# One inference step of a hybrid attention and state-space layer: z products moved between other products, a reordered middle, and a split end of the last matrix product

## The chip, the cores and the metric

The kernel runs on all 8 cores of one Trainium2 chip. Each core handles 64 tokens of the prompt and the 8 new tokens of one decoded sequence, 72 columns in all. No core waits for another. The time is that of the slowest core in device microseconds, as the median of several executions.

## The reference

One decoder layer is computed, in float32, for a prompt of 512 tokens and for 8 sequences with 8 new tokens each and 2048 cached ones:

```
h = rmsnorm(x);  q_lat, kv_lat, k_pe, z, xbc, dt = split(h @ w_in)
q = rmsnorm(q_lat) @ w_uq;  q_abs = q_nope @ w_uk     # w_uk: key weights
c = rmsnorm(kv_lat);  attention of q_abs, q_pe over c, k_pe (and the paged cache);  @ w_uv
conv of xbc with 4 taps, silu;  chunked state-space scan;  y * silu(z), grouped rmsnorm
x += concat(o_attn, o_ssm) @ w_out
x += relu(rmsnorm(x) @ w_up) ** 2 @ w_down;  y = rmsnorm(x)
```

Outputs are y, the new latents and rotated keys, the new states and the last columns of the convolution's input.

## The kernel before

**Precision.** Most products are made of float32 operands that are cut into a rounded part (high, `...H`, `whi`, `uhi`) and a remainder (low, `...L`, `wlo`, `low`). ScalarE makes the high part with a copy, VectorE the low part with a subtraction, and TensorE runs three products: high-high, high-low and low-high. Some small products run in full float32; each of these stands in the trace as two matmul records. The z products are such.

**Order.** There is no planner. Each engine has its list written out by hand, and semaphores with names tie the lists together: a later wait of an engine holds back all that follows it there.

**First part.** The projections for every prompt token are made in blocks, `window(0)` to `window(8)`: eight K tiles (`window_tile(g, k)`) of six matmuls each, into one pair of PSUM banks. `gemm_done` counts finished blocks. With the ninth the region of `xh` and `xl` is free: SP then fills four late slots there (L334), and GpSimd gathers the paged cache (L427, L429). The projections for the core's own columns (q, C and z) come through `stream`, whose weights lie in seven slots of two blocks each. The four z blocks (L1310) write columns of bank 0. VectorE scales z by the row norm (L1022), and ScalarE applies SiLU.

**Middle.** `absorb(g)` multiplies four heads of q by the key weights into banks 6 and 7 (L1354); ScalarE evacuates them (`absorbed`), VectorE makes the low part (`absorbed_low`). `to_tokens(n)` turns a block of the convolution's output (L1348) in pair 2, and `natural(n)` on ScalarE (L564) empties that pair: each `to_tokens` waits for the `natural` of the one before. `prompt_scores(i)` makes the scores of two heads in seven matmuls (L1457 to L1461), `prompt_max`, `prompt_exp`, `inverse_sum` and `normalised` the softmax. The state-space products lie between. `turned_probabilities` and `probabilities_low` cut the turned probabilities in two parts. `turn(q)` and `seq_scores(q)` turn the cache and make its scores; `turned(q)` empties the turned block, on ScalarE for even q and on VectorE for odd q.

**The stream.** Units j of 128 x 1024 weights: 8 for `w_out`, 32 for `w_up`, 32 for `w_down`. SP loads two units in one chunk as soon as `blocks_done` says that TensorE has used up the slot. `unit_high(j)` on ScalarE (L497) and `low(j)` on VectorE (L1086) split them, and TensorE multiplies (L1331 to L1335) into bank 2 (left 512 columns of the result) and bank 3 (right 512).

**The end.** For the last matrix product, units k = 0 to 29 run both halves in turn; then come units 30 and 31 for the left half and after that for the right half. `scaled_residual` adds each half (L1163), ScalarE squares it with a sum (L746), VectorE multiplies by the final gain; after the sum, root and reciprocal, ScalarE and VectorE scale one half each, and two transfers store y.

## Time and profile before

| | |
|---|---|
| median of 3 runs | 260.23 us (260.0 to 265.83) |
| the profiled execution | 260.42 us |
| its span, slowest core (7) | 258.4 us |
| spans of the other cores | 253.7 to 256.8 us |
| busy on core 7 | TensorE 244.5, VectorE 205.2, ScalarE 161.7, GpSimd 39.4 us |
| chain that ended last | TensorE 64%, VectorE 16%, transfers 9%, ScalarE 6% |
| bytes moved | 56.74 MB, mean 220 GB/s |

The span runs from the first to the last instruction of core 7, and 2.0 us of the execution's time lie around it. Matmul ends are modelled, so neighbouring records overlap: the distance between starts is the cost of one. Idle time ahead of an instruction stands in square brackets with what ended it.

### The profile page before, as it was taken

How to read it: one execution, taken by the hardware profiler on the slowest of the kernel's cores; microseconds unless marked ns; L12 is line 12 of the kernel's file. 1: busy time of each engine (PE TensorE's matmuls, PEld its weight loads, DVE VectorE, ACT ScalarE, POOL GpSimd, SP SyncE). 2: the span in 40 equal slices, each digit the busy share in tenths (PEclk: the TensorE clock that was granted, in tenths of full speed). 3: DMA queues.
4: the chain of work that ended last, by engine and by line, in shares of the span. 5: the costliest groups of instructions: out<-in, count | busy, mean ns of one | idle time of the engine just before them, and what ended most of it. 6: DMA issues, size and time to landing. Idle time of an engine off the chain costs nothing.

```text
span 258.4 us, 4018 instructions; the slowest of 8 cores (253.7 to 258.4 us)
## 1 busy us (share of the span) xinstructions
PE 244.5 (95%) x1542; PEld 188.7 (73%) x1542; DVE 205.2 (79%) x306; ACT 161.7 (63%) x248; POOL 39.4 (15%) x62
## 2 busy tenths in 40 slices
PE   7699999999999999997999999999999999999890
PEld 3399999989999998875987866656666666665460
DVE  0498579999999299566986887999999988877684
ACT  2497277733363425829773857599688779666643
POOL 3004003211100303213797000000000000000000
PEclk9979999999999999999999999999999999999997
DMA  4997994670400399970046034999999999999801
GB/s 103 278 365 226 302 339 164 263 189 19 159 0 3 123 287 318 320 301 3 0 175 233 0 95 128 341 309 301 330 330 349 337 346 341 350 339 336 335 2 46
DMA packets 10533, 56.74 MB, mean 220 GB/s; under 512 B 2122, under 2 KB 2122, under 8 KB 5074
## 3 DMA queue, kind: packets, MB, share of 16 engines
q1 hardware_dynamic: 9142, 52.72, 60.6%
q0 software_dynamic: 224, 2.36, 3.0%
q10 hardware_dynamic: 1148, 1.41, 1.8%
q8 instruction: 12, 0.20, 0.3%
q14 instruction: 7, 0.06, 0.1%
HBM read 55.55 MB, written 0.93 MB: 219 GB/s over the span
## 4 chain that ended last, share of the span: by engine, by line
PE 64%; DVE 16%; DMA 9%; ACT 6%; issue 2%; ACTq 0%; SPq 0%; DVEq 0%
PE pair L1255 11%; PE pair L1331 9%; PE pair L1335 9%; PE pair L1332 9%; PE pair L1310 6%; DMA slot<-in_str 6%; DMA xw<-in_x 3%; DVE low L1086 3%; PE pair L1354 1%; PE pair L1591 1%; DVE wlo L809 1%; DVE rk L925 1%; DVE cacc L887 1%; PE pair L1348 1%; PE pair L1267 1%
## 5 line engine op out<-in xcount | busy, mean ns | idle before, releaser
L1086 DVE TENSOR_TENSOR low<-slot,uhi 128x1024 fp32r<-128x1024 f32 x71 | 87.9, 1270 | 9.2 <-ACT uhi L497 8.5
L497 ACT ACTIVATE uhi<-slot 128x1024 fp32r<-128x1024 f32 x72 | 73.2, 1052 | 18.9 <-DMA slot<-in_str 17.1
L1255 PE MATMUL pair<-xh,whi 128*128 128x260 f32 x128 | 37.0, 289 | 0.0
L1255 PE MATMUL pair<-xl,whi 128*128 128x260 f32 x128 | 36.3, 283 | 0.0
L1255 PE MATMUL pair<-xh,wlo 128*128 128x260 f32 x128 | 36.3, 283 | 0.0
L1331 PE MATMUL pair<-uhi,hidH 128*72 128x512 f32 x64 | 25.6, 400 | 0.9 <-DVE low L1086 0.9
L1331 PE MATMUL pair<-uhi,xg2H 128*72 128x512 f32 x64 | 26.1, 408 | 0.0
L1335 PE MATMUL pair<-uhi,hidL 128*72 128x512 f32 x64 | 25.2, 393 | 0.0
L1335 PE MATMUL pair<-uhi,xg2L 128*72 128x512 f32 x64 | 25.2, 393 | 0.0
L1332 PE MATMUL pair<-low,xg2H 128*72 128x512 f32 x64 | 25.2, 393 | 0.0
L1332 PE MATMUL pair<-low,hidH 128*72 128x512 f32 x64 | 25.1, 392 | 0.0
L1255 PEld LDWEIGHTS pair<-xh,whi 128*128 128x128 f32 x128 | 24.4, 191 | 0.0
L1255 PEld LDWEIGHTS pair<-xl,whi 128*128 128x128 f32 x128 | 24.4, 190 | 0.0
L1255 PEld LDWEIGHTS pair<-xh,wlo 128*128 128x128 f32 x128 | 24.3, 190 | 0.0
L1310 PE MATMUL pair<-xg,slot 128*128 128x72 f32 (+1 forms) x144 | 16.4, 275 | 0.0
L1310 PEld LDWEIGHTS pair<-xg,slot 128*128 128x128 f32 x144 | 16.2, 192 | 0.1
L1331 PEld LDWEIGHTS pair<-uhi,hidH 128*72 128x72 f32 x64 | 9.0, 141 | 8.1 <-DVE low L1086 2.9
L455 POOL TENSOR_TENSOR ckvL<-ckv,ckvH 128x512 fp32r<-128x512 f32 x8 | 13.1, 1674 | 5.8 <-DVE cat L1100 5.8
L1335 PEld LDWEIGHTS pair<-uhi,xg2L 128*72 128x72 f32 x64 | 9.0, 141 | 5.8
L1335 PEld LDWEIGHTS pair<-uhi,hidL 128*72 128x72 f32 x64 | 9.1, 142 | 5.8
L1331 PEld LDWEIGHTS pair<-uhi,xg2H 128*72 128x72 f32 x64 | 9.2, 143 | 5.4
L1332 PEld LDWEIGHTS pair<-low,hidH 128*72 128x72 f32 x64 | 9.1, 142 | 4.8
(337 smaller groups left out, 477.9 us busy)
## 6 DMA issues: line engine op xcount, KB each, us to landing
slot<-in_str SPq DMA_DIRECT2D x40, 1024.0 KB, 12.5
wraw<-in_win SPq DMA_DIRECT2D x8, 512.0 KB, 8.2
xw<-in_x SPq DMA_DIRECT2D x4, 520.0 KB, 11.1
wuq<-in_wuq SPq DMA_DIRECT2D x1, 1152.0 KB, 12.9
con<-in_con SPq DMA_DIRECT2D x1, 524.0 KB
wuk<-in_wuk SPq DMA_DIRECT2D x1, 512.0 KB, 9.6
wuv<-in_wuv SPq DMA_DIRECT2D x1, 512.0 KB, 4.3
slot<-in_str SPq DMA_DIRECT2D x1, 512.0 KB, 13.9
```

Of the source, the lines that this page charges most:

```text
L455: pool.tensor_tensor(ckvL[:, 2 * q:2 * q + 2, :], ckv[:, 2 * q:2 * q + 2, :], ckvH[q][:].bitcast(f32), ALU.subtract).then_inc(sem("ckv_spl ...
L497: act.activation(uhi[high_buffer(j)][:], slots[s][:, b, :, :].rearrange("p k n -> p (k n)"), ACT.Copy).then_inc(sem("hi_ready"), 1)
L809: dve.tensor_tensor(wlo[g % 3][:], wraw[g % 3][:], whi[g % 3][:].bitcast(f32), ALU.subtract).then_inc(sem("w_split"), 1)
L887: link(dve.scalar_tensor_tensor(q_[:, 0:w], p_[:, k:k + w], wk[k], q_[:, 0:w], ALU.mult, ALU.add))
L925: link(dve.reciprocal(rk[:], rk[:]))
L1086: dve.tensor_tensor(lows[s][:, b, :], slots[s][:, b, :, :].rearrange("p k n -> p (k n)"), uhi[high_buffer(j)][:].bitcast(f32), ALU.subtrac ...
L1255: m = pe.matmul(pair[u][:, h, 0:HALF], a[g % 3][:, k, :], b[:, k, h * HALF:(h + 1) * HALF], start=k == 0 and q == 0, stop=k == KT - 1 and ...
L1267: m = pe.matmul(out[0:64], whi[0][:, k, 0:64], xl[:, k, xs], start=False, stop=False)
L1310: m = pe.matmul(out, slots[s][:, b % 2, k, :], rhs(k), start=start and n == 0, stop=stop and n == KT - 1)
L1331: pe.matmul(out, aH, wH, start=start, stop=False)
L1332: pe.matmul(out, aH, wL, start=False, stop=False)
L1335: m = pe.matmul(out, aL, wH, start=False, stop=stop)
```

## The change

- On TensorE, four parts of the second `absorb` stand behind tiles 2 to 5 of `window(8)`, and the eight products of the first z block, two behind each of tiles 4 to 7.
- The other three z blocks are put between the matmuls of the first three `prompt_scores`. `to_tokens(3)` and the row products follow the first scores. `to_tokens(4)` and `to_tokens(5)` stand next to each other, behind the second scores.
- On ScalarE, the high part of cT comes directly after `absorbed(1)`, SiLU of z behind the third `normalised`, and the second turned probabilities behind the turned rotary keys.
- On VectorE, the low part of `c_tok` and the scaling of z come later, the additions to the states come ahead of the low probabilities, and one of these goes behind the first turned cache block.
- At the end, units 28 to 31 (`LAST` = 28) run the left half, then the right half in two quarters of 256 columns into banks 0 and 1. What bank 3 holds is added meanwhile. Squares are summed in three pieces, of which two go into the root's bias. The left half is scaled and multiplied by the gain in one instruction.

```diff
@@ -81,6 +81,7 @@
+LAST = 28
@@ -606,19 +607,17 @@
-            natural(2)
...
-            silu(4)
...
+            natural(2)
+            silu(4)
...
+            silu(5)
...
-            silu(5)
-            act.wait_ge(sem("z_evac"), 1)
-            act.activation(z[:], z[:], ACT.Silu).then_inc(sem("z_silu"), 1)
@@ -653,6 +652,8 @@
+            act.wait_ge(sem("z_evac"), 1)
+            act.activation(z[:], z[:], ACT.Silu).then_inc(sem("z_silu"), 1)
@@ -661,7 +662,6 @@
-            turned_probabilities(PT_ORDER[1])
@@ -682,6 +682,7 @@
+                    turned_probabilities(PT_ORDER[1])
@@ -773,13 +774,16 @@
-            squared(2)
-            squared(3)
+            for n, (cols, at_) in enumerate(((slice(0, HD), 20), (slice(HD, HD + 256), 21), (slice(HD + 256, D), 26))):
+                act.wait_ge(sem("res_ready"), n + 3)
+                act.activation(sq2[:, cols], xt[:, cols], ACT.Square, accum_out=small[0:NO, at_:at_ + 1]
+                               ).then_inc(sem("res_squared"), 1)
...
-            act.activation(small[0:NO, 22:23], small[0:NO, 22:23], ACT.Sqrt, bias=eps[0:NO], scale=1.0 / D
+            act.wait_ge(sem("res_squared"), 5)
+            act.activation(small[0:NO, 22:23], small[0:NO, 26:27], ACT.Sqrt, bias=small[0:NO, 27:28], scale=1.0 / D
...
-            act.wait_ge(sem("y_gained"), 2)
+            act.wait_ge(sem("y_gained"), 1)
@@ -1016,11 +1020,6 @@
-            dve.wait_ge(sem("att_high"), 4)
-            dve.tensor_tensor(c_tokL[:], c_tok[:], c_tokH[:].bitcast(f32), ALU.subtract).then_inc(sem("att_split"), 1)
-            dve.wait_ge(sem("blocks_done"), S_OUT)
-            dve.tensor_tensor(z[:], bank(0)[:, 0:4 * NO].rearrange("p (a n) -> p a n", a=4), each(rx_own, 4), ALU.mult
-                              ).then_inc(sem("z_evac"), 1)
@@ -1032,6 +1031,9 @@
+            dve.wait_ge(sem("blocks_done"), S_OUT)
+            dve.tensor_tensor(z[:], bank(0)[:, 0:4 * NO].rearrange("p (a n) -> p a n", a=4), each(rx_own, 4), ALU.mult
+                              ).then_inc(sem("z_evac"), 1)
@@ -1046,6 +1048,8 @@
+            dve.wait_ge(sem("att_high"), 4)
+            dve.tensor_tensor(c_tokL[:], c_tok[:], c_tokH[:].bitcast(f32), ALU.subtract).then_inc(sem("att_split"), 1)
@@ -1073,12 +1077,11 @@
-            probabilities_low(2)
-            probabilities_low(3)
-            dve.wait_ge(sem("xdd_ready"), 3)
...
+                dve.wait_ge(sem("xdd_ready"), b + 2)
...
+            probabilities_low(2)
@@ -1094,6 +1097,7 @@
+            probabilities_low(3)
@@ -1158,10 +1162,10 @@
-            def scaled_residual(h):
-                dve.scalar_tensor_tensor(half(xt, h), bank(2 + h)[0:NO, :], small[0:NO, 24:25], half(xt, h), ALU.mult, ALU.add
-                                         ).then_inc(sem("res_ready"), 1)
+            def scaled_residual(cols, out):
+                own = xt[:, cols]
+                return dve.scalar_tensor_tensor(own, out, small[0:NO, 24:25], own, ALU.mult, ALU.add)
@@ -1218,25 +1222,26 @@
-            for h in range(2):
-                if h == 0:
-                    dve.wait_ge(sem("half_done"), 2)
-                else:
-                    dve.wait_ge(sem("blocks_done"), N_STREAM)
-                if h == 0:
-                    dve.wait_ge(sem("scale_ready"), 1)
-                scaled_residual(h)
-                dve.wait_ge(sem("res_ready"), h + 3)
-                dve.tensor_tensor(half(yt, h), half(xt, h), half(gf, h), ALU.mult).then_inc(sem("y_gained"), 1)
-            dve.wait_ge(sem("res_squared"), 4)
-            dve.tensor_tensor(small[0:NO, 22:23], small[0:NO, 20:21], small[0:NO, 21:22], ALU.add
-                              ).then_inc(sem("res_summed"), 1)
+            dve.wait_ge(sem("scale_ready"), 1)
+            dve.wait_ge(sem("blocks_done"), S_DOWN + LAST)
+            link(scaled_residual(slice(HD, D), bank(3)[0:NO, :]))
+            dve.wait_ge(sem("half_done"), 2)
+            scaled_residual(slice(0, HD), bank(2)[0:NO, :]).then_inc(sem("res_ready"), 1)
+            for q in range(2):
+                dve.wait_ge(sem("half_done"), 3 + q)
+                scaled_residual(slice(HD + 256 * q, HD + 256 * q + 256), bank(q)[0:NO, 0:256]).then_inc(sem("res_ready"), 1)
+                if q == 0:
+                    dve.wait_ge(sem("res_squared"), 4)
+                    link(dve.tensor_tensor(small[0:NO, 23:24], small[0:NO, 20:21], small[0:NO, 21:22], ALU.add))
+                    dve.tensor_scalar(small[0:NO, 27:28], small[0:NO, 23:24], 1.0 / D, EPS, ALU.mult, ALU.add
+                                      ).then_inc(sem("res_summed"), 1)
+            dve.wait_ge(sem("res_ready"), 5)
+            dve.tensor_tensor(half(yt, 1), half(xt, 1), half(gf, 1), ALU.mult).then_inc(sem("y_gained"), 1)
...
-            dve.wait_ge(sem("y_gained"), 1)
...
-            dve.tensor_scalar(half(yt, 0), half(yt, 0), small[0:NO, 25:26], None, ALU.mult).then_inc(sem("y_ready"), 1)
+            dve.scalar_tensor_tensor(half(yt, 0), half(xt, 0), small[0:NO, 25:26], half(gf, 0), ALU.mult, ALU.mult
+                                     ).then_inc(sem("y_ready"), 1)
@@ -1298,6 +1303,13 @@
+                    if g == 8 and 2 <= k < 6:
+                        absorb_part(k - 2)
+                    if g == 8 and k >= 4:
+                        if k == 4:
+                            evacuated_window(7)
+                        z_product(0, 2 * (k - 4))
+                        z_product(0, 2 * (k - 4) + 1)
@@ -1347,6 +1359,30 @@
+            def z_product(a, k):
+                b = S_Z + a
+                c = b // 2
+                s, _ = slot_of(c)
+                if k == 0 and b % 2 == 0:
+                    uses = sum(slot_of(i)[0] == s for i in range(c + 1))
+                    pe.wait_ge(sem(f"slot_arrived{s}"), 16 * uses)
+                m = pe.matmul(bank(0)[:, NO * a:NO * a + NO], slots[s][:, b % 2, k, :], xg[:, k, 3:NC_OWN],
+                              start=k == 0, stop=k == KT - 1)
+                if k == KT - 1:
+                    m.then_inc(sem("blocks_done"), 1)
+            def absorb_part(i):
+                if i == 0:
+                    pe.wait_ge(sem("qabs_ready"), 1)
+                    pe.wait_ge(sem("att_split"), 3)
+                for k in range(2):
+                    m = pe.matmul(bank(6 + k)[:, NO * i:NO * i + NO], wuk[:, 4 + i, P * k:P * k + P], qs[:, 4 + i, :],
+                                  start=True, stop=True)
+                if i == 3:
+                    m.then_inc(sem("qabs_mm"), 1)
@@ -1430,24 +1466,16 @@
-            pe.wait_ge(sem("qabs_ready"), 1)
-            pe.wait_ge(sem("att_split"), 3)
-            absorb(1)
-            evacuated_window(7)
-            for a in range(4):
-                stream(S_Z + a, bank(0)[:, NO * a:NO * a + NO], lambda k: xg[:, k, 3:NC_OWN])
-            to_tokens(3)
-            pe.wait_ge(sem("qabs_ready"), 2)
-            pe.wait_ge(sem("att_split"), 4)
-            for h in range(H):
-                m = pe.matmul(bank(6 + h // 4)[0:NO, NO * (h % 4):NO * (h % 4) + NO],
-                              ident[DT, 32 + h:33 + h].to_broadcast([8, NO]), acs[DT, PRIOR:T], start=True, stop=True)
-            m.then_inc(sem("rows_mm"), 1)
-            def prompt_scores(i):
+            def rows():
+                pe.wait_ge(sem("qabs_ready"), 2)
+                pe.wait_ge(sem("att_split"), 4)
+                for h in range(H):
+                    m = pe.matmul(bank(6 + h // 4)[0:NO, NO * (h % 4):NO * (h % 4) + NO],
+                                  ident[DT, 32 + h:33 + h].to_broadcast([8, NO]), acs[DT, PRIOR:T], start=True, stop=True)
+                m.then_inc(sem("rows_mm"), 1)
+            def prompt_scores(i, a=None):
@@ -1455,17 +1483,28 @@
+                    if a is not None:
+                        z_product(a, 3 * k)
...
+                    if a is not None:
+                        z_product(a, 3 * k + 1)
...
+                    if a is not None:
+                        z_product(a, 3 * k + 2)
...
-            prompt_scores(0)
+                if a is not None:
+                    z_product(a, 6)
+                    z_product(a, 7)
+            prompt_scores(0, 1)
+            to_tokens(3)
+            rows()
+            evacuated_window(8)
+            prompt_scores(1, 2)
...
-            evacuated_window(8)
-            prompt_scores(1)
...
-            prompt_scores(2)
+            prompt_scores(2, 3)
@@ -1732,19 +1771,27 @@
-                product(J_DOWN + k, n, hidH[:, k, :], hidL[:, k, :], bank(2 + n)[0:NO, :], start=k == 0, stop=k == 31,
-                        done=n == 1, half_done=True)
-            for k in range(30):
+                product(J_DOWN + k, n, hidH[:, k, :], hidL[:, k, :], bank(2 + n)[0:NO, :], start=k == 0,
+                        stop=k == (31 if n == 0 else LAST - 1), done=n == 1, half_done=True)
+            for k in range(LAST):
...
-            for n in range(2):
-                for k in range(30, 32):
-                    down(k, n)
+            pe.wait_ge(sem("hid_split"), 8)
+            for k in range(LAST, 32):
+                down(k, 0)
+            for q in range(2):
+                for k in range(LAST, 32):
+                    wH, wL = weights(J_DOWN + k, slice(HD + 256 * q, HD + 256 * q + 256))
+                    out = bank(q)[0:NO, 0:256]
+                    pe.matmul(out, hidH[:, k, :], wH, start=k == LAST, stop=False)
+                    pe.matmul(out, hidH[:, k, :], wL, start=False, stop=False)
+                    m = pe.matmul(out, hidL[:, k, :], wH, start=False, stop=k == 31)
+                m.then_inc(sem("half_done"), 1)
```

## Rows read from the trace of the kernel before

**Rows 1.** Stages: busy us of each engine, clock, transfer share, GB/s
```profile
205.00:220.00 15.00, 15.00 (x70) 9.24 (x69) 12.83 (x14) 12.24 (x17) 0.00 (x0) 1.00 0.99 343
```

**Rows 2.** Chain that ended last, 79 to 97 us: start, us, what
```profile
79.90 5.74 PE pair L1255 x48
...
86.18 1.93 PE pair L1354 x16
88.11 7.29 PE pair L1310 x64
...
95.95 1.18 PE pair L1446 x16
```

**Rows 3.** Timeline of TensorE, 100 to 104 us: start, us, engine, line, operation
```profile
100.97 0.65 PE L1348 MATMUL pair<-con,xc 128*112 128x128 f32 x4
...
101.48 0.48 PE L1457 MATMUL pair<-cTH,qabsH 128*128 128x512 f32 x1
...
103.19 0.42 PE L1473 MATMUL pair<-xcC,xc 128*72 128x72 f32 x4
```

**Rows 4.** Timeline of TensorE, 129 us: cached scores beside output products
```profile
129.09 0.33 PE L1591 MATMUL pair<-qabsD,CTr 128*128 128x64 f32 x2
129.23 0.43 PE L1599 MATMUL pair<-uhi,catH 128*72 128x512 f32 x1
129.50 0.33 PE L1591 MATMUL pair<-qabsD,CTr 128*128 128x64 f32 x2
```

**Rows 5.** Timeline of ScalarE, 89 to 143 us
```profile
89.47 1.08 ACT L614 ACTIVATE cTH<-cT 128x1024 fp32r<-128x1024 f32 x1
...
95.99 0.60 ACT L564 ACTIVATE xnat<-pair 112x512 f32<-112x512 f32 x1 [4.50 <-PE pair L1349]
...
114.28 0.69 ACT L630 ACTIVATE Pm<-pair,small 128x512 f32<-128x512 f32 x1 [4.81 <-DVE small L983]
...
118.29 1.07 ACT L653 ACTIVATE PTmH<-pair 128x512 fp32r<-128x512 f32 x2
...
136.89 1.28 ACT L713 ACT_TABLE_LOAD   x1
142.60 0.64 ACT L713 ACTIVATE pS<-pS 128x512 f32<-128x512 f32 x1 [4.43 <-DVE pS L1130]
```

**Rows 6.** Timeline of VectorE, 90 to 121 us
```profile
90.58 1.23 DVE L1014 TENSOR_TENSOR cTL<-cT,cTH 128x1024 fp32r<-128x1024 f32 x1 [0.80 <-ACT cTH L614]
...
118.97 1.29 DVE L1074 TENSOR_TENSOR PTmL<-pair,PTmH 128x512 fp32r<-128x512 f32 x2 [2.39 <-ACT PTmH L653]
120.17 0.68 DVE L1081 TENSOR_TENSOR hp<-hp,pair 128x512 f32<-128x512 f32 x1
```

**Rows 7.** Timeline of GpSimd, 117 us
```profile
117.21 1.05 POOL L448 TENSOR_TENSOR h<-h,se 128x512 f32<-128x512 f32 x1
```

**Rows 8.** Timeline of TensorE, 122 us: first cached scores
```profile
122.11 0.70 PE L1584 MATMUL pair<-qpb,KRr 128*128 128x256 f32 x2 [1.27 <-ACT CTr L680]
```

**Rows 9.** Timeline of SP's queue, 150 to 157 us
```profile
156.59 0.33 SPq L334 DMA_DIRECT2D slot<-in_str  x1
```

**Rows 10.** Transfers by line: count, us to landing
```profile
ckv<-in_kv,ids POOLq DMA_INDIRECT x1, 19.9
```

**Rows 11.** Timeline of all engines, 243 to 256 us
```profile
243.87 6.00 DVE L1086 TENSOR_TENSOR low<-slot,uhi 128x1024 fp32r<-128x1024 f32 x5 [1.48 <-ACT uhi L497]
...
245.27 2.96 ACT L497 ACTIVATE uhi<-slot 128x1024 fp32r<-128x1024 f32 x3 [0.49 <-DMA slot<-in_str]
...
250.04 0.40 PE L1331 MATMUL pair<-uhi,hidH 128*72 128x512 f32 x1
...
251.90 0.40 PE L1335 MATMUL pair<-uhi,hidL 128*72 128x512 f32 x1
...
252.33 0.75 DVE L1163 SCALAR_TENSOR_TENSOR xt<-pair,small,xt 72x512 f32<-72x512 f32 x1
...
255.34 0.32 ACTq L784 DMA_DIRECT2D out_y<-yt  x1
```

## The prediction

> **What bounds the kernel now.** I read the profile in four passes. First the slices and the table of stages: the question is which resource has no idle left in which stage. From about 161 us to the end of the weight stream TensorE, the DMA queues and nearly VectorE are all full: 15.00 of 15 us, a DMA share of 0.99 and 12.83 us [rows 1]. The stream starts again only when TensorE frees a slot, at 156.59 [rows 9], and runs at one rate until the last pieces land. So whatever makes TensorE reach that point earlier moves the whole second half by the same amount, and the end depends on the last landings and not only on TensorE.
>
> Second, the chain of waits between 79.90 and 123 us. It runs almost without a break over TensorE: the last projection block 5.74 us, the second half of the key-weight products 1.93 us, the four z blocks 7.29 us, then small products [rows 2]. A change of order alone brings nothing there, unless it removes idle time.
>
> Third, the timeline of the stretch from 100 to 130 us, for what stops TensorE. The larger stop is 1.27 us ahead of the first score product of the cached keys, at 122.11 [rows 8]. It depends on ScalarE and VectorE together: ScalarE has a 4.81 us hole before the last prompt exponential, VectorE has 2.39 us ahead of its first probability remainder and is then dense [rows 5, 6].
>
> Fourth, the tail. On core 7 the last three high parts start when their chunk lands at 245.27; VectorE makes five remainders in 6.00 us, so the last one is ready at 249.87; TensorE starts the last unit at 250.04. The last matmul starts at 251.90, and its result is read at 252.33 or just after; the output transfer is issued at 255.34 [rows 11].
>
> **The change part by part, TensorE in the middle.** The inserted products are the same instructions as before, so I cost their work at zero, with this check. When TensorE alternates short and long products, a pair of 64-column passes and one 512-column matmul take 129.50 - 129.09 = 0.41 us together [rows 4]. Apart, the pair costs 7.29/64 x 2 = 0.23 us (72 columns, z form [rows 2]) and the long one (103.19 - 101.48)/7 = 0.24 us, the seven products of one score group [rows 3], 0.47 us together. So interleaving may save up to 0.06 us for each of 24 z products, 1.4 us at most, if all of that difference belonged to the alternation. The row has a 72-column stationary operand in its long matmul and narrower passes, while the score products have 128, which must be loaded behind a short pass. I take zero, and keep both ends: 0 and -1.4.
>
> Working forward from 79.90: window 8 with four key parts and one z block ends at 79.90 + 5.74 + 1.93 + 7.29/4 = 89.4. The second key product is complete after tile 5, at 79.9 + 6 x 5.74/8 + 1.93 + 2 x 0.23 = 86.6, against 88.1 before. ScalarE then evacuates it (0.8 us) and rounds cT (1.08 us, now moved ahead of the transposed copy), VectorE makes the remainder (1.23 us) [rows 5, 6]: ready at 89.7. TensorE needs it after one group of transposes, at 89.9. No wait, by 0.2 us. The first score group with z block 1 ends at 93.4, transposes 3 at 93.9, the row products at 95.1, the second score group with z block 2 at 98.7, transposes 4 at 99.2.
>
> **Here the change adds a wait.** Transposes 5 now follow transposes 4 directly, and they write the bank which ScalarE must first empty: two evacuations, 95.99 to about 96.8 where the earlier one ran, 0.85 us with its signal [rows 5]. Before, the second score group covered this. TensorE stands for 0.85 to 0.95 us, and queued behind it are transposes 5, the third score group and all the state-space products. Bounds: 0 and +1.0; I take +0.9. The third score group, z block 3 in it, therefore ends about 104.2 instead of 103.3, the fourth group 0.95 us late.
>
> **What rides along.** The late slots and the cache gather wait for the last projection block, whose completion moves from 85.6 to 89.0. That shifts four chunks and GpSimd's gather by 3.3 us; the gather took 19.9 us to land [rows 10], from 88 to 108, and is wanted at 115: cost nothing, with 3 to 4 us of cover left. SP's later chunks 9 and 10 also wait for z blocks, but are used first at 156 or later. On VectorE the z scaling now waits for the third score group (about 3 us of standing); the sum behind it and the third maximum start at 104.9, as early as before. ScalarE's SiLU of z moves between two exponentials. This adds two table switches. Each load takes 1.28 us, and one at 136.89 was issued before the wait that held its exponential to 142.60, so a load doesn't wait for its data [rows 5]. 2 x 1.28 + 0.44 = 3.0 us fit into the hole of 4.81 us: cost nothing; bounds 0 and, as a rival below, +0.8.
>
> **What is given back between 117 and 129 us.** VectorE's two state additions (0.68 us for the first, the second alike) move ahead of the remainders, into the 2.39 us hole; GpSimd's scaling of the second state, 1.05 us, bounds the second one [rows 6, 7]. ScalarE takes its root and the turned keys ahead of the second probability copy, 0.5 us of the 1.07 for two [rows 5]. Following each with everything 0.95 us late: additions done 119.9, first remainder 120.6, turned cache 121.4, where TensorE can start the score product it starts at 122.11 now. Later the turned rows go over VectorE's first low part, whose start hangs on cat, finished 0.1 to 0.3 us earlier than now. So the lateness is recovered, and little beyond: I take -0.25 us net for the middle at 128.6. Bounds: +1.0 (nothing recovered) and -1.3 (recovered, no wait at the transposes).
>
> **The split end.** The last four units run left half first, then two quarters of 256 columns. The matmul work is the same (12 of 512 columns against 24 of 256), but its dependence isn't: the last unit's remainder is now needed with 3 + 12 long-matmul equivalents to go, before it was 9. At (251.90 - 250.04)/8 = 0.2325 us each [rows 11] that is 3.5 against 2.1 us after unit 71 is ready. With the old margin of 0.17 us, TensorE ends 1.25 us later on this core. What it buys: after the last matmul, the residual runs over 256 columns instead of 512 (1.23 us for 1024 and 0.68 for 512 [rows 6] give an estimate of 0.27 us), the square too (1.08 for 1024 and 0.60 for 512 [rows 5], 0.24 us), and one addition leaves the path, about 0.18 us. Saved 0.7 us of the present 255.34 - 252.33 = 3.0 us [rows 11]. Net +0.6 us, with bounds -0.7 (TensorE wouldn't have to wait for the last remainder) and +0.9.
>
> **Sum.** 260.42 (profiled execution: span 258.4 and 2.0 around it) - 0.25 + 0.6 = 260.8. Its time is 0.2 above the median of the runs shown, so 260.6.
>
> **Against a rule.** In the trace the first exponential follows its load at once (the 1.28 us of the loads in [rows 5]). The Trainium skill, "ScalarE: Activation LUTs", section "What ACT_TABLE_LOAD costs", puts a switch at about 2.66 us, with a drain beside the load, and under "Table sets: the hidden batching unit" it advises batching functions by set. By that figure the two switches and SiLU would take 5.8 us, an estimate, and outlast the hole by about 1 us. The rival on table switches stands for it.
>
> **Rivals.**
> - Weights early enough. If the last chunks lead TensorE by more than 1.4 us on the slowest core, the tail gives -0.7: total -0.95, 259.3. For it: some cores show no wait near the end. Against: core 7, the slowest, waits for remainders, and its margin is 0.17 us. Chance 0.15.
> - The middle gives more. The wait at the transposes doesn't show or interleaving saves its 0.06 us each: -1.3 + 0.6, so 259.5. Chance 0.12.
> - Slower: the wait at transposes 5 is carried to the stream. If the first cached score product starts after 122.1, the slots come free late and the last landings move with it: +0.95 + 0.6, so 261.8. It decides from the point at which ScalarE's root or VectorE's additions fail to run early; GpSimd's second scaling, ending near 119.3, is the narrow place. Chance 0.18.
> - Table switches reach the path: if each load holds ScalarE for as long again as it runs, 4 x 1.28 + 0.44 = 5.6 us stand against the hole of 4.81 us [rows 5], the last prompt exponential comes 0.8 later, and with it the stream: 261.4. Chance 0.05.
> - The forecast, 260.6: chance 0.42. What is left (0.08) is other landings on the slowest core.
>
> **The range.** The rivals' values run from 259.3 to 261.8, and 0.4 us on each side stand for which core is slowest and for its last landings, so 258.9 to 262.2. About 2% (5.2 us) is what a measurement of this kernel can tell from no change; no case reaches it. Faster by over 2%: 0.03, within: 0.94, slower: 0.03.
>
> **What would show it.** A stop of TensorE of 0.8 to 1 us between the two transposes near 99 us; two more table loads between 110 and 114; the first cached score product at 121 to 122; chunk 13 issued within 0.3 us of 156.3; remainders still just in time at the end, with TensorE waiting for units 69 to 71, and about 2.3 us from the last matmul to the output's issue. I'm wrong if TensorE doesn't wait in the last four units, or if the stream restarts more than 0.7 us off.

## The result, and the profile after

The changed kernel takes 262.48 us in the median of 31 runs (260.39 to 264.18). The kernel before, run beside it on the same chips, has a median of 266.8 us. The medians can't be compared, because disturbed executions of the kernel before are in its median; with those left out on both sides the ratio after/before is **1.0068, interval 1.0036 to 1.0099**: some 1.8 us slower. I had forecast 260.6 us, a middle that gives 0.25 us back and an end that costs 0.6.

The profiled execution took 260.98 us, with a span of 258.9 on core 7. That is only 0.5 us more than the 258.4 of before, and no measure of the change: core 7 reached window 8, ahead of everything that was moved, 1.5 us earlier (78.13 against 79.65). Its granted clock had been 0.83 from 10 to 20 us before, and was 1.00 there now. So I read stages, each from one row to another on TensorE, which begin and end at the same work in both kernels:

- A: first matmul of window 8 to first state-space product
- B: to the first cached score product
- C: to the first output product beside the scores
- D: to the first up-matrix product of the stream
- E: from the end of the last remainder to the start of the last matmul
- F: from there to the issue of the output

| core 7, us | A | B | C | D | A to D | E | F |
|---|---|---|---|---|---|---|---|
| before | 23.54 | 18.92 | 7.12 | 29.52 | 79.10 | 2.03 | 3.44 |
| after | 25.51 | 17.50 | 7.72 | 29.48 | 80.21 | 3.52 | 2.71 |

A is equal to 0.02 on all eight cores of each kernel, and B, C, D and F to 0.1 on nearly all, so a tenth counts here. E is equal only in the changed kernel; before, it runs from 1.95 to 2.55 us. The middle costs 1.1 us and the end 0.7 (mean of E + F over the cores: 5.53 to 6.22): 1.8 us, or 0.7%, which is the measured ratio. Chunk 13 is issued 76.94 us after window 8's start before [rows 9] and 78.04 after:

```profile
156.17 1.99 SPq L335 DMA_DIRECT2D slot<-in_str  x2
```

The stream itself is as full as it was [rows 1], so nothing makes up for a late start:

```profile
205.00:220.00 15.00, 15.00 (x70) 9.31 (x69) 13.18 (x14) 11.92 (x17) 0.00 (x0) 1.00 0.99 344
```

**Stage A.** TensorE's timeline of the changed kernel; in brackets stand idle time and its releaser. PEld rows are loads of the stationary operand (weights), PE rows the matmuls:

```profile
80.12 0.28 PE L1260 MATMUL pair<-xl,whi 128*128 128x260 f32 x1
80.24 0.28 PE L1260 MATMUL pair<-xh,wlo 128*128 128x260 f32 x1
80.45 0.52 PEld L1382 LDWEIGHTS pair<-qs,wuk 64*128 64x128 f32 x4
80.45 0.66 PE L1382 MATMUL pair<-qs,wuk 64*128 64x72 f32 x4
81.04 0.19 PEld L1260 LDWEIGHTS pair<-xh,whi 128*128 128x128 f32 x1
81.04 0.39 PE L1260 MATMUL pair<-xh,whi 128*128 128x260 f32 x1
81.27 0.28 PE L1260 MATMUL pair<-xl,whi 128*128 128x260 f32 x1
...
87.17 0.28 PE L1260 MATMUL pair<-xh,wlo 128*128 128x260 f32 x1
87.18 0.53 PEld L1371 LDWEIGHTS pair<-xg,slot 128*128 128x128 f32 x4
87.29 0.56 PE L1371 MATMUL pair<-xg,slot 128*128 128x72 f32 x4
87.63 0.19 PEld L1260 LDWEIGHTS pair<-xh,whi 128*128 128x128 f32 x1
87.66 0.36 PE L1260 MATMUL pair<-xh,whi 128*128 128x260 f32 x1
87.86 0.28 PE L1260 MATMUL pair<-xl,whi 128*128 128x260 f32 x1
...
98.06 0.60 PE L1360 MATMUL pair<-con,xc 128*112 128x128 f32 x4
...
99.71 0.62 PE L1360 MATMUL pair<-con,xc 128*112 128x128 f32 x4 [0.94 <-ACT xnat L566]
...
100.20 0.48 PE L1485 MATMUL pair<-cTH,qabsH 128*128 128x512 f32 x1
...
103.64 0.36 PE L1512 MATMUL pair<-xcC,xc 128*72 128x72 f32 x3
```

The window's matmuls follow each other by 0.12 us. Between tiles 2 and 3 lies a quarter of a key-weight product, four passes over 64 rows. From the start of L1260 at 80.24 to that of the second matmul behind it, at 81.27, are 1.03 us; two steps of 0.12 are the window's own, so the place took 0.79 us. A quarter of the 1.93 us of [rows 2] is 0.48. It costs **0.31 us more than the same four passes among their like**, with no idle time marked: it shows only in the spacing of starts. With a quarter of a z block in such a place, 128 rows, the same measure gives 87.86 - 87.17 - 0.24 = 0.45 us, against 7.29 / 16 = 0.46 in [rows 2]: nothing. The stop at transposes 5 is 0.94 us in brackets, which count from the modelled end of the matmul before. A score group with its z block takes 103.64 - 100.20 = 3.44 us (the first two 3.45 and 3.47), where the two apart take 1.71 [rows 3] and 7.29 / 4 = 1.82 [rows 2].

The load rows show what differs at these places. The load for the key-weight quarter starts together with its matmul (80.45), and so does the load behind it (81.04). This is so at all four places, also where a z product follows. The z product's load starts 0.11 us ahead of its matmul (87.18, 87.29), and the window load behind it 0.03 ahead (87.63, 87.66).

**Stages B and C.** First TensorE, then ScalarE, VectorE and GpSimd, of the changed kernel:

```profile
121.14 0.70 PE L1623 MATMUL pair<-qpb,KRr 128*128 128x256 f32 x2 [0.21 <-DVE CTr L1097]
...
128.22 0.67 PE L1623 MATMUL pair<-qpb,KRr 128*128 128x256 f32 x2 [0.59 <-DVE CTr L1097]
```
```profile
109.94 1.28 ACT L656 ACT_TABLE_LOAD   x1
111.24 0.45 ACT L656 ACTIVATE z<-z 128x288 f32<-128x288 f32 x1
111.70 1.28 ACT L629 ACT_TABLE_LOAD   x1
114.73 0.69 ACT L629 ACTIVATE Pm<-pair,small 128x512 f32<-128x512 f32 x1 [1.75 <-DVE small L987]
```
```profile
103.84 0.46 DVE L1035 TENSOR_TENSOR z<-pair,rx 128x288 f32<-128x288 f32 x1 [3.46 <-PE pair L1371]
...
117.81 0.69 DVE L1083 TENSOR_TENSOR hp<-hp,pair 128x512 f32<-128x512 f32 x1 [0.78 <-POOL hp L449]
118.74 0.69 DVE L1083 TENSOR_TENSOR h<-h,pair 128x512 f32<-128x512 f32 x1 [0.25 <-POOL h L449]
...
121.00 0.68 DVE L1078 TENSOR_TENSOR PTmL<-pair,PTmH 128x512 fp32r<-128x512 f32 x1
...
122.67 0.91 DVE L1104 SCALAR_TENSOR_TENSOR cat<-xc,vec,ysm 128x72 f32<-128x72 f32 x4
...
125.17 2.30 DVE L1089 TENSOR_TENSOR low<-slot,uhi 128x1024 fp32r<-128x1024 f32 x1
127.39 0.68 DVE L1097 COPY CTr<-pair 128x512 f32<-128x512 f32 x1
```
```profile
117.66 1.05 POOL L449 TENSOR_TENSOR h<-h,se 128x512 f32<-128x512 f32 x1
123.66 13.13 POOL L456 TENSOR_TENSOR ckvL<-ckv,ckvH 128x512 fp32r<-128x512 f32 x8 [4.95 <-DVE cat L1104]
```

The stop of 1.27 us ahead of the first cached scores [rows 8] is 0.21 now, and B is 1.4 us shorter. The additions do run in the hole, bounded by GpSimd's two scalings as I had it. But C is 0.6 longer: 7 us behind the first cached scores TensorE stands again, 0.59 us, for a turned copy that VectorE makes only after its first low part. In the kernel before this stop was 0.22 us:

```profile
128.59 0.67 PE L1584 MATMUL pair<-qpb,KRr 128*128 128x256 f32 x2 [0.22 <-DVE CTr L1094]
```

Behind the first turned copy VectorE now does a probability remainder (121.00) that it did earlier before, ahead of the additions [rows 6], and so finishes cat 2.44 us after the first cached score starts (123.58 - 121.14; before 1.85).

**The end**, all engines, to be read against [rows 11]:

```profile
244.73 2.96 ACT L498 ACTIVATE uhi<-slot 128x1024 fp32r<-128x1024 f32 x3 [1.48 <-DMA slot<-in_str]
245.82 3.50 DVE L1089 TENSOR_TENSOR low<-slot,uhi 128x1024 fp32r<-128x1024 f32 x3 [1.13 <-ACT uhi L498]
...
249.38 0.46 PE L1343 MATMUL pair<-uhi,hidH 128*72 128x512 f32 x1 [0.22 <-DVE low L1089]
...
252.84 0.28 PE L1793 MATMUL pair<-uhi,hidL 128*72 128x256 f32 x1
...
253.16 0.48 DVE L1168 SCALAR_TENSOR_TENSOR xt<-pair,small,xt 72x256 f32<-72x256 f32 x1
...
255.55 0.34 ACTq L788 DMA_DIRECT2D out_y<-yt  x1
```

The last remainder is ready at 249.32, and TensorE starts on it at 249.38, after a wait of 0.22 us. From there it has 3.5 us of matmuls where it had 1.9. The shorter residual and square and the addition off the path bring 0.73 of it back.

### The profile page after: what moved, and what is told of

The parts are those of the page before. It is cut to its first block, busy times and chain, and to the rows that moved or that the text cites. A ratio compares the mean times of both kernels' runs of the same rounds, so it can differ in the third digit from the quotient of the medians.

```text
span 258.9 us, 4049 instructions; the slowest of 8 cores (256.7 to 258.9 us)
## 1 busy us (share of the span) xinstructions
PE 245.1 (95%) x1554; PEld 189.0 (73%) x1554; DVE 206.4 (80%) x308; ACT 164.7 (64%) x252; POOL 39.3 (15%) x62
## 4 chain that ended last, share of the span: by engine, by line
PE 65%; DVE 17%; DMA 9%; ACT 4%; issue 2%; SPq 0%; ACTq 0%; DVEq 0%
PE pair L1260 11%; PE pair L1343 9%; PE pair L1347 9%; PE pair L1344 9%; DMA slot<-in_str 6%; DVE low L1089 4%; PE pair L1322 3%; DMA xw<-in_x 3%; PE pair L1371 2%; PE pair L1526 1%; DVE wlo L813 1%; DVE rk L929 1%; DVE cacc L891 1%; PE pair L1360 1%; PE pair L1630 1%
## 5 line engine op out<-in xcount | busy, mean ns | idle before, releaser
L1260 PE MATMUL pair<-xh,whi 128*128 128x260 f32 x128 | 37.3, 291 | 0.0
L1260 PE MATMUL pair<-xh,wlo 128*128 128x260 f32 x128 | 36.1, 282 | 0.0
L1260 PE MATMUL pair<-xl,whi 128*128 128x260 f32 x128 | 36.1, 282 | 0.0
L1343 PE MATMUL pair<-uhi,hidH 128*72 128x512 f32 x60 | 24.1, 402 | 1.7 <-DVE low L1089 1.6
L1260 PEld LDWEIGHTS pair<-xh,whi 128*128 128x128 f32 x128 | 24.1, 188 | 0.3
L1260 PEld LDWEIGHTS pair<-xl,whi 128*128 128x128 f32 x128 | 24.1, 188 | 0.0
L1260 PEld LDWEIGHTS pair<-xh,wlo 128*128 128x128 f32 x128 | 24.1, 188 | 0.0
L1347 PE MATMUL pair<-uhi,hidL 128*72 128x512 f32 x60 | 23.7, 394 | 0.0
L1344 PE MATMUL pair<-low,hidH 128*72 128x512 f32 x60 | 23.6, 393 | 0.0
L456 POOL TENSOR_TENSOR ckvL<-ckv,ckvH 128x512 fp32r<-128x512 f32 x8 | 13.1, 1677 | 4.9 <-DVE cat L1104 4.9
L1347 PEld LDWEIGHTS pair<-uhi,hidL 128*72 128x72 f32 x60 | 8.5, 142 | 5.4
L1344 PEld LDWEIGHTS pair<-low,hidH 128*72 128x72 f32 x60 | 8.5, 142 | 4.4
L1344 PEld LDWEIGHTS pair<-low,xg2H 128*72 128x72 f32 x64 | 9.1, 142 | 3.4
L1371 PEld LDWEIGHTS pair<-xg,slot 128*128 128x128 f32 x64 | 10.8, 190 | 1.1
```

The costliest lines, as they stand in the source:

```text
L456: pool.tensor_tensor(ckvL[:, 2 * q:2 * q + 2, :], ckv[:, 2 * q:2 * q + 2, :], ckvH[q][:].bitcast(f32), ALU.subtract).then_inc(sem("ckv_spl ...
L1260: m = pe.matmul(pair[u][:, h, 0:HALF], a[g % 3][:, k, :], b[:, k, h * HALF:(h + 1) * HALF], start=k == 0 and q == 0, stop=k == KT - 1 and ...
L1343: pe.matmul(out, aH, wH, start=start, stop=False)
L1344: pe.matmul(out, aH, wL, start=False, stop=False)
L1347: m = pe.matmul(out, aL, wH, start=False, stop=stop)
L1371: m = pe.matmul(bank(0)[:, NO * a:NO * a + NO], slots[s][:, b % 2, k, :], xg[:, k, 3:NC_OWN], start=k == 0, stop=k == KT - 1)
```

## The experiments

All stage lengths below are those of core 7 where no other is named. They are the evidence. The ratios of whole times have intervals of 0.3% to 1.3% on each side, and chips differ by over 1 us in the stream, so they can only support it.

**The end put back** (the changed kernel with the end of before):

```diff
-            for q in range(2):
-                dve.wait_ge(sem("half_done"), 3 + q)
-                scaled_residual(slice(HD + 256 * q, HD + 256 * q + 256), bank(q)[0:NO, 0:256]).then_inc(sem("res_ready"), 1)
...
+                scaled_residual(h)
...
-            for k in range(LAST):
+            for k in range(30):
```

> The changed kernel with the end of the one before: units 0 to 29 in both halves, then two units left, then right, one square for each half. My theory: the split end costs 0.7 us, because the path from the last low part to the output's issue is 6.22 us in the changed kernel and 5.54 before. So this kernel shows 5.5 us there, leaves the middle as in the changed kernel (25.5 us from the first matmul of window 8 to the first state-space product), and takes 0.7 us less than the changed kernel: about 1.0 us over the kernel before. Rival: the split end gains, as its shorter tail behind the last matmul (2.70 against 3.44 us) suggests; then this kernel is 0.7 us slower than the changed one.

Measured: A 25.51, B 17.49, C 7.73, and E + F 1.95 + 3.43 = 5.38. Ratio to before 0.9991 (0.9942 to 1.004), which doesn't show the 1.0 us that was expected over the kernel before. The split end alone accounts for the 0.8 us between this and the changed kernel's 6.23 (mean of the cores: 5.41 and 6.22), and nothing of the middle depends on it.

**The split end alone**, in the kernel before:

```diff
+LAST = 28
+            for n, (cols, at_) in enumerate(((slice(0, HD), 20), (slice(HD, HD + 256), 21), (slice(HD + 256, D), 26))):
...
```

> The kernel before with the split end alone. My theory: 6.2 us from the last low part to the output's issue instead of 5.5, all else as before, so 0.7 us slower than before. Rival (the end hides its price where TensorE and not the weights leads): no difference, or up to 0.7 us faster, with less than 3.5 us from the last low part to the last matmul.

Measured: A 23.54, B 18.91, C 7.12, so the middle is that of before, and E + F = 3.51 + 2.70 = 6.21. Six of the eight cores agree in A, B and C, and all eight in E + F. This is the mirror of the first run. Its whole time, 268.39, gives no ratio.

**The key-weight quarters together**, behind tile 5:

```diff
-                    if g == 8 and 2 <= k < 6:
-                        absorb_part(k - 2)
+                    if g == 8 and k == 5:
+                        for i in range(4):
+                            absorb_part(i)
```

> The changed kernel with the four parts of the key-weight products together behind tile 5, instead of one behind each of tiles 2 to 5. My theory: each place where products with 64 rows stand between window matmuls costs 0.3 us over their own 0.48 us, so four places cost 1.24 us and one costs 0.3. From the first matmul of window 8 to the first state-space product: 24.6 us instead of 25.5; about 0.9 us faster in all. Rival: the extra belongs to each small product between window matmuls, or to the z products; then 25.5 us stay.

Measured: A 24.48, which is 1.03 less, of the 1.24 that four places cost by their spacing, so the one place that is left costs 0.2; B and C as in the changed kernel. On TensorE (core 4) the sixteen passes stand in one row:

```profile
84.10 2.00 PE L1383 MATMUL pair<-qs,wuk 64*128 64x72 f32 x16
86.03 0.67 PE L1372 MATMUL pair<-xg,slot 128*128 128x72 f32 x4
```

From 84.10 to 86.03 are 1.93 us, to the hundredth what the block took in [rows 2]. Ratio 1.0021 (0.997 to 1.0073).

**Transposes 5 behind the third score group**, as before the change, the z block after them:

```diff
             to_tokens(4)
+            prompt_scores(2)
             to_tokens(5)
-            prompt_scores(2, 3)
+            for k in range(KT):
+                z_product(3, k)
```

> The changed kernel with transposes 5 behind the third score group, which no longer has z products in it; the last z block follows transposes 5. My theory: the wait of 0.94 us between transposes 4 and 5 goes, as the score group of 1.7 us covers ScalarE's evacuation; 0.09 us of the interleaving is lost. From the first matmul of window 8 to the first state-space product: 24.7 instead of 25.5 us, and 0.8 us in all. Rival: the stretch behind it is set by ScalarE's and VectorE's chains, so the stall moves to a later wait (the copy of the state or the maxima) and less than 0.3 us is left at the first output product.

Measured: A 24.39, 1.12 less, against a wait of 0.94; B 17.47 and C 7.73 unchanged. The wait is gone and didn't come back elsewhere. Ratio 1.0016 (0.9955 to 1.0077).

```profile
97.02 0.60 PE L1360 MATMUL pair<-con,xc 128*112 128x128 f32 x4
...
97.48 0.48 PE L1485 MATMUL pair<-cTH,qabsH 128*128 128x512 f32 x1
```

The starts show why it is more than 0.94. Transposes 4 took 99.71 - 98.06 = 1.65 us with the stop behind them, and take 97.48 - 97.02 = 0.46 here. So the stop cost 1.19 us of TensorE's time; what follows gives the other 0.07 back.

**The order of ScalarE and VectorE put back**, with the rest of the change kept:

```diff
+            turned_probabilities(PT_ORDER[1])
             act.wait_ge(sem("g_summed"), 1)
...
+            probabilities_low(2)
+            probabilities_low(3)
+            dve.wait_ge(sem("xdd_ready"), 3)
             dve.wait_ge(sem("h_mm"), 1)
```

> The changed kernel with ScalarE's and VectorE's order between the last probabilities and the first cached scores as before: both probability copies ahead of the root, both low probabilities ahead of the state additions. My theory: the 1.45 us that the stretch to the first cached score product is shorter comes from this reorder, so it goes back to 18.9 us and the next one to 7.1; 0.8 us later at the first output product. Rival: the stretch is shorter because the softmax and SiLU moved; then 17.5 stays.

Measured (one execution, 266.70 us): A 25.51, B 18.90, C 7.13. So the reordering alone is worth 26.03 - 25.22 = 0.8 us. It gives that whatever A is: B is 17.5 and C 7.7 in all the kernels here that keep it (but the last, which changes C), while their A runs from 23.36 to 26.26. It is a fixed saving, not a recovery of lateness.

**More inserted products, but of 128 rows.** The key quarters stand together, and the four places hold two matmuls of 72 columns each instead, with a stationary operand of 128 rows; their sums are used nowhere:

```diff
                     if g == 8 and 2 <= k < 6:
-                        absorb_part(k - 2)
+                        for i in range(2):
+                            pe.matmul(bank(6 + i)[:, NO * (k - 2):NO * (k - 2) + NO], mean_g[:], xg[:, k, 3:NC_OWN],
...
```

> Key parts together behind tile 5, and at the old four places (behind tiles 2 to 5) two products of the same width, but with 128 rows in the stationary operand, whose results nobody reads. It adds four passes at each place. My theory: the extra 0.3 us of a place belongs to the change between 64 and 128 rows, so these places cost only their passes, 0.46 us each: 24.5 + 1.8 = 26.3 us from window 8 to the state-space products. Rival: any small full-precision product between window matmuls costs 0.3 us more: 27.3 us or over.

Measured (one execution, 265.25 us): A 26.26. Against the 24.48 with the quarters together that is 1.78 us for sixteen passes, or 0.445 for a place, the price of four passes in a z block (0.456). A place by itself costs nothing, and an alternation of shapes doesn't either. What costs is that the products inserted have 64 rows.

**The best version.** Both edits of the middle together, and the split started later: LAST = 30, the first partial sum taken behind both quarters.

```diff
-LAST = 28
+LAST = 30
```

> The changed kernel with three mends: key parts together behind tile 5, transposes 5 behind the third score group with z block 3 after them, and the split end from unit 30 instead of 28, with the partial sum of squares behind both quarters' additions. My theory: 1.03 + 1.12 us less before the state-space products (23.4 us from window 8), with the recovery behind them kept (17.5 and 7.7 us), so 1.0 us under the kernel before at the stream's restart; and about 5.1 us from the last low part to the output's issue against 5.5 before. In all 1.3 us under the kernel before. Rival: the recovery was only lateness made good, and it shrinks by what the first stretch gains, so the stretches 17.5 and 7.7 grow again to 18.9 and 7.1; then only the end's 0.4 us is left.

Measured, on a second chip: A 23.36 on all cores, which is the two single savings together (25.51 - 1.03 - 1.12), B 17.49, C 7.73; E + F is 4.92 in the mean of the cores. Median 260.78 us, ratio **0.9912 (0.9856 to 0.9969)**. The stages say 1.0 us less in the middle and 0.6 at the end than before, 0.6% together, inside the interval.

The changed kernel ran beside it once more:

> The changed kernel itself, on the chip on which the next ones run, as their measure. 25.5 us from the first matmul of window 8 to the first state-space product, 17.5 to the first cached score product, 7.7 to the first output product beside the scores, 29.5 to the first product of the up matrix; 6.2 us from the last low part to the output's issue. Both theories expect it 1.7 us (0.7%) over the kernel before.

Measured: the stages A to F again as in the first profile, within 0.02; ratio 1.012 (0.9993 to 1.0247), too wide to say more than the first.

The best version ran again on a third chip:

> The kernel with the three mends once more, as the measure of the next one on its chip. 23.4, 17.5, 7.7 and 29.5 us in the four stretches from window 8 on, 4.9 us from the last low part to the output's issue; 1.6 us under the kernel before by these (0.6%).

Measured: median 260.52, ratio 0.9869 (0.9776 to 0.9962); A 23.36, E + F 2.09 + 2.72 = 4.81, in the mean of the cores 4.97. Its end, on core 6:

```profile
252.77 0.28 PE L1795 MATMUL pair<-uhi,hidL 128*72 128x256 f32 x1
...
253.09 0.48 DVE L1168 SCALAR_TENSOR_TENSOR xt<-pair,small,xt 72x256 f32<-72x256 f32 x1 [0.19 <-PE pair L1795]
...
255.49 0.34 ACTq L788 DMA_DIRECT2D out_y<-yt  x1
```

With the split two units later, TensorE has 6 long equivalents less to do behind the last remainder, and the end still has its short residual.

**GpSimd held back.** The first low part takes 2.30 us where VectorE's remainder of the same shape takes 1.23 [rows 6], and GpSimd's subtractions (L456) run beside it. Here GpSimd starts them only behind that low part:

```diff
             pool.wait_ge(sem("o_ready"), 4)
+            pool.wait_ge(sem("lo_dve"), 1)
```

> The same with one wait more: GpSimd starts its subtractions for the cache only when VectorE has made the low part of unit 0. This low part takes 2.3 us beside GpSimd's subtraction and 1.2 us where GpSimd rests, and TensorE waits 0.59 us for the copy behind it. My theory: the low part takes 1.2 us, the wait of 0.59 us goes, and the stretch from the first cached score product to the first output product is 7.1 us instead of 7.7, with nothing lost later, as GpSimd has over 5 us until its first result is wanted: 0.6 us less in all. Rival: the copy waits for ScalarE's high part anyway, or GpSimd's later work slows the next low parts as much; then 7.7 us stays or comes back before the first product of the up matrix (29.5 us).

Measured: the first half came as expected, C 6.89 and no wait for the turned copy. But D is 32.46, 3.0 more, and so it is on all eight cores. Median 261.97, ratio 0.9957 (0.9924 to 0.9989): slower than the best version. VectorE, GpSimd, TensorE and then stretches with the granted clock (the last three figures of a stretch are clock, transfer share and GB/s), all of this kernel:

```profile
124.41 1.23 DVE L1090 TENSOR_TENSOR low<-slot,uhi 128x1024 fp32r<-128x1024 f32 x1 [0.36 <-ACT uhi L499]
...
138.91 2.17 DVE L1129 TENSOR_SCALAR dgm<-con,small 64x64 f32<-64x64 f32 x1
```
```profile
125.77 12.97 POOL L457 TENSOR_TENSOR ckvL<-ckv,ckvH 128x512 fp32r<-128x512 f32 x8 [7.68 <-PE pair L1611]
138.70 2.34 POOL L463 TENSOR_TENSOR low<-slot,uhi 128x1024 fp32r<-128x1024 f32 x1
```
```profile
141.14 0.43 PE L1677 MATMUL pair<-dgm,ones 64*128 64x64 f32 x2 [2.02 <-DVE dgm L1129]
...
143.38 0.63 PE L1664 MATMUL pair<-PTmL,c_tokH 128*128 128x512 f32 x1
143.81 0.63 PE L1662 MATMUL pair<-PTmH,c_tokH 128*128 128x512 f32 x1
```
```profile
138.00:141.00 3.00, 1.12 (x6) 0.52 (x4) 2.51 (x2) 0.00 (x0) 3.00 (x2) 1.00 0.84 304
141.00:144.00 3.00, 2.86 (x9) 2.31 (x10) 1.81 (x6) 1.38 (x3) 0.04 (x1) 0.67 0.05 19
144.00:147.00 3.00, 3.00 (x16) 2.57 (x15) 2.50 (x3) 2.50 (x6) 0.00 (x0) 0.76 0.00 0
```

GpSimd's own low part now runs from 138.70 to 141.04, across the tiny operation that builds the maxima's diagonal, and that takes 2.17 us, to 141.08. In the best version it is 0.25 us, and GpSimd's low part has ended 0.33 us ahead of it (136.59 + 3.38 = 139.97), on core 6:

```profile
140.30 0.25 DVE L1128 TENSOR_SCALAR dgm<-con,small 64x64 f32<-64x64 f32 x1
```

TensorE stands 2.02 us for it, and afterwards runs for some 3 us at a lower granted clock: its 512-column matmuls start every 0.43 us instead of 0.23. The clock falls on all eight cores (0.50 to 0.88 from 141 to 144 us), and on none of them in the best version (1.00). The 0.8 us won at one collision cost 3.0 at the next.

## Why the prediction was wrong

**The step that failed** is the price of the inserted products: "The inserted products are the same instructions as before, so I cost their work at zero", with bounds of 0 and -1.4. The row I took those bounds from [rows 4] has stationary operands of 128 rows on both sides, as the z products have, and for these it holds: in stage A the three score groups with z products between them are 0.06 to 0.09 us shorter (3.44 to 3.47 against 1.71 + 1.82). The key-weight quarters have 64 rows [rows 2], the tile that [rows 4] doesn't show. Their four places cost 4 x 0.31 = 1.24 us. By the distances between starts, A grew by 1.22 (the places; their block took 1.94 before) + 1.19 (the wait) - 0.25 (z products between others) - 0.19 (the other transposes) = 1.97. I had +0.95.

**The second miss is a size**: what the reordering gives back. I had followed the rows forward "with everything 0.95 us late" and found the lateness recovered and 0.25 more, 1.2 in all. It is worth 0.8 at each lateness that was measured. B gave 1.4. But I had cat finish 0.1 to 0.3 us earlier; from window 8's start it finished 1.1 later (45.45 us, before 44.31), because the 1.97 us of lateness were in VectorE's chain and the new order took only 0.8 of them off; one remainder now stands between the first turned copy and the reciprocal. That held up the low part and the turned copy behind it, and C took 0.6 back. The middle so came to +1.97 - 0.82 = +1.15 instead of -0.25.

**The wait at transposes 5** was right in place and cause. Its bracket of 0.94 us is the 0.85 to 0.95 that I predicted, but between starts it cost 1.19, so the term was 0.25 too small. It was carried to the stream, my rival of 261.8 with its chance of 0.18. Its sign came: put on the time scale of before (1.52 us later on core 7), the first cached score product starts at 122.66, after the 122.1 named there. Its narrow place is in the rows too: VectorE's second addition waits 0.25 us for GpSimd's second scaling, which ends at 120.23 on that scale and not near 119.3. What the rival had otherwise is the reason: the additions kept their place in the new order, and came late because A was 1.97 and not 0.95 us longer.

**The split end** was right in direction and mechanism. It came to +0.7 for +0.6: F gave 0.73 (predicted 0.7), and E grew by 1.49 on core 7 where I had 1.25 to 1.4. The "about 2.3 us" to the output's issue counted from the last residual addition, where it is 255.55 - 253.16 = 2.39.

**Table switches** cost nothing, as forecast. The two loads take 1.28 us each, SiLU begins 0.02 us behind the first, and after the second ScalarE stands 1.75 us for its data. The Trainium skill, "ScalarE: Activation LUTs", section "What ACT_TABLE_LOAD costs", has about 2.66 us for a switch, about half of it the load and the rest a drain. The trace agrees with the load, 1.28 us, and not with the drain, as no such gap stands on either side of the first load here (the instruction before it ends 0.02 us ahead of it); the measurement decides.

**What rode along** cost nothing either. Behind VectorE's stand of 3.46 us for the z scaling, the third maximum began 26.2 us after window 8's start where it had begun after 25.7, so not "as early as before", but in time. TensorE didn't wait for the first score group. The gather landed in 20.2 us (19.9 before [rows 10]) without anyone waiting for it.

**The sum.** I had +0.35 us in all (-0.25 + 0.6), and the stages show +1.8. Of the 1.45 us between them, 1.22 are the term which I had called an identity. The reordering (0.4), the wait (0.25) and the end (0.1) were mis-sized, and 0.5 came back in small terms. The rest of the 1.9 us between 260.6 and the median is the start of the sum: 262.48 / 1.0068 = 260.7, where I began from 260.2. The median lies 0.3 us above my range, whose slow end had the wait carried to the stream but no price for the places. The change stays within 2%, to which I had given 0.94.

One of my own signs of being wrong came: the stream restarts 78.04 us after window 8's start where I had 76.65 (156.3 - 79.65): 1.4 us off, and so more than 0.7. That chunk 13's bare time on core 7, 156.17, lies within 0.3 us of the 156.3 I had named is luck, as that core reached window 8 1.5 us earlier.

## What to carry to other kernels

Before a product is moved between others, look at the rows of its stationary operand as well as its columns, and bound the move by a trace row that has both shapes; where there is none, the bound above zero must stay open. A wait that was covered by the work between two uses of a bank comes back in full when that work is moved, so move the filler and not the second use. A later start of the split is free to try: count the matmuls that still depend on the last landing, and split no earlier than the shorter residual pays for.

## What the runs showed of the hardware

- **64 rows between 128.** Four fp32 passes with a 64-row stationary operand take 0.48 us among their like, and 0.79 between matmuls with 128-row operands. Passes of 128 rows in the same places take 0.45, as in a block. No idle time is marked; only the spacing of starts shows it. The load rows show what differs: into and out of the 64-row products each load starts with its own matmul (80.45, 81.04), and into the 128-row products 0.11 us ahead of it (87.18, 87.29). The Trainium skill, "TensorE: Matmul & The Clock Gate", section "Step-by-step: what each phase is for", says that the next weights are loaded while a matmul runs when the row groups don't conflict or the load goes to the background buffer, and that the time of a load scales with columns, not rows. The trace agrees where all operands have 128 rows, and on the time of a load: four loads of 128 columns take 0.52 us with 64 rows and 0.53 with 128. At a change of rows the load doesn't go ahead; which of the two conditions fails there, no row shows. That this missing overlap is the whole of the 0.31 us is a reading of the rows, as no run changes it alone.
- **VectorE beside GpSimd.** A subtraction of two tensors of 128x1024 takes 2.30 us while GpSimd subtracts, and 1.23 with GpSimd idle. A 64x64 operation took 2.17 us instead of 0.25, and ended within 0.04 us of GpSimd's instruction. The Trainium skill, "SBUF — State Buffer", section "SBUF: two separate sides", has the two engines share one pair of ports, as an exclusive lock that the first to start holds for its whole instruction; it names VectorE instructions with two inputs in SBUF, as the subtraction is, or in a mode of two ports. Both rows agree; in which mode the 64x64 operation ran, no row shows. That GpSimd caused the second was not tried by itself.
- **The clock.** In the last kernel the clock of core 7's TensorE was 1.00 in the stretch with its stop of 2.02 us, and 0.67 and 0.76 in the two stretches of 3 us behind it, a mixture of its two levels: 512-column matmuls start every 0.43 us at 1.2 GHz and every 0.23 at 2.4. The stops of 0.94 and 0.59 us in the changed kernel left core 7's mean at 0.998.
